# Two-layer decoder trunk on one core: the last two output units and every norm in halves of 272 tokens, first modulation steps interleaved with products, smaller first loads, a prefix scan three steps later

**Profile.** One profiled execution on the slowest core, in us unless ns is written; L12 is line 12 of the kernel. 1 busy time (PEld: TensorE's weight loads), 2 busy tenths in 40 slices (PEclk: granted clock), 3 DMA queues, 4 the chain that ended last, 5 costly groups with the idle time before them and its releaser, 6 DMA issues.

```text
span 3187.3 us, 54385 instructions
## 1 busy us (share of the span) xinstructions
PE 3128.8 (98%) x23612; PEld 2793.5 (88%) x23612; DVE 1168.0 (37%) x1979; ACT 823.9 (26%) x1215; POOL 138.4 (4%) x269
## 2 busy tenths in 40 slices
PE   8999999999999999999999999999998999999999
PEld 6999998877677899999999999988776878999999
DVE  3333334344432344333343333342544223443333
ACT  3221224232321122212222212242324212322121
POOL 0000000000411000000000000000003120000000
PEclk9999999999999999999999999999999999999999
DMA  6444432111348432333223444312022682322212
GB/s 246 151 173 156 159 131 93 68 53 40 101 155 272 143 121 90 139 142 115 85 80 138 168 172 149 131 54 93 29 75 64 205 282 89 128 80 87 100 70 78
DMA packets 118735, 390.85 MB, mean 123 GB/s; under 512 B 12784, under 2 KB 63312, under 8 KB 100320
## 3 DMA queue, kind: packets, MB, share of 16 engines
q1 hardware_dynamic: 100464, 338.36, 30.0%
q0 software_dynamic: 14432, 34.09, 3.1%
q10 hardware_dynamic: 3600, 14.91, 1.2%
HBM read 373.62 MB, written 13.69 MB: 122 GB/s over the span
## 4 chain that ended last, share of the span: by engine, by line
PE 86%; DMA 3%; issue 3%; DVE 3%; ACT 2%; POOLq 2%; POOL 1%; SPq 0%; ACTq 0%; DVEq 0%
PE g L839 77%; PE q L839 4%; PE tb L839 4%; DMA w<-in_w_up 2%; POOLq L805 1%; DMA area<-in_w_ada 1%; POOL area L806 1%; PE tb L842 1%; DVE w_lo L2003 1%; ACT area L1801 0%; DMA area<-in_cache_f 0%; ACT area L1807 0%; POOLq L806 0%; ACT w_hi L1498 0%; DVE area L1928 0%
## 5 line engine op out<-in xcount | busy, mean ns | idle before, releaser
L1498 ACT ACTIVATE w_hi<-w 128x1024 fp32r<-128x1024 f32 (+2 forms) x232 | 265.7, 1147 | 1232.9 <-PE g L839 908.6
L839 PE MATMUL g<-h_hi,w_hi 128*128 128x272 f32 x2688 | 560.6, 290 | 4.7 <-DVE w_lo L2003 4.0
L839 PE MATMUL g<-h_hi,w_lo 128*128 128x272 f32 x2688 | 556.1, 288 | 0.0
L839 PE MATMUL g<-h_lo,w_hi 128*128 128x272 f32 x2688 | 552.9, 287 | 0.0
L2003 DVE TENSOR_TENSOR w_lo<-w,w_hi 128x1024 fp32r<-128x1024 f32 (+2 forms) x232 | 309.6, 1336 | 491.8 <-ACT w_hi L1498 488.7
L839 PEld LDWEIGHTS g<-h_hi,w_hi 128*128 128x128 f32 x2688 | 421.5, 189 | 23.9 <-ACT area L1508 21.3
L839 PEld LDWEIGHTS g<-h_lo,w_hi 128*128 128x128 f32 x2688 | 420.8, 188 | 0.0
L839 PEld LDWEIGHTS g<-h_hi,w_lo 128*128 128x128 f32 x2688 | 420.3, 188 | 0.0
L839 PE MATMUL g<-h_hi,w_rest 128*128 128x272 f32 x1280 | 359.6, 289 | 0.0
L839 PE MATMUL g<-acts_hi,w_hi 128*128 128x272 f32 x1408 | 294.9, 291 | 0.7 <-issue 0.7
L839 PE MATMUL g<-acts_hi,w_lo 128*128 128x272 f32 x1408 | 291.5, 289 | 0.0
(11 more groups left out here) (305 smaller groups left out, 4354.2 us busy)
## 6 DMA issues: line engine op xcount, KB each, us to landing
w<-in_w_up SPq DMA_DIRECT2D x44, 2048.0 KB, 8.1
w<-in_w_ada SPq DMA_DIRECT2D x32, 2048.0 KB, 8.1
w<-in_w_in SPq DMA_DIRECT2D x16, 2048.0 KB, 8.6
w<-in_w_down SPq DMA_DIRECT2D x16, 1536.0 KB, 7.0
w<-in_w_gate SPq DMA_DIRECT2D x48, 512.0 KB, 5.6
w<-in_w_down SPq DMA_DIRECT2D x16, 1280.0 KB, 5.5
area<-in_cache_k SPq DMA_DIRECT2D x72, 256.0 KB, 4.1
area<-in_cache_v SPq DMA_DIRECT2D x72, 256.0 KB, 4.3
```

The source lines that it names most:

```text
L839: return pe.matmul(o, a, b, start=start, stop=stop, skip_group_check=True, **kw)
L1498: ac.activation(WH[i % 2][:, 0:n], W[place][:, o:o + n], ACT.Copy).then_inc(s_wh, 1)
```

**Starting point.**

| | before |
|---|---|
| median of 3 runs | 3190.87 us (3188.72 to 3192.12) |
| the profiled execution, its own time | 3189.03 us |
| its span, first to last instruction | 3187.3 us |
| TensorE busy | 3128.8 us (98%) |
| VectorE busy | 1168.0 us (37%) |
| ScalarE busy | 823.9 us (26%) |
| DMA, mean over the span | 123 GB/s |
| `keep_warm` products (`g<-cst`) | 190 instructions, 48.7 us of TensorE busy time |
| mean granted TensorE clock | 0.990 |

**Computes.**

```python
def rmsnorm(x, g):
    return x * lax.rsqrt(jnp.mean(x * x, axis=-1, keepdims=True) + EPS) * g

def modulated_norm(x, g, shift, scale):
    return rmsnorm(x, g) * (1 + scale[:, None]) + shift[:, None]

def half_ffn(x, mod, g, w_up, w_down):
    h = modulated_norm(x, g, mod[:, 0], mod[:, 1])
    a, b = jnp.split(h @ w_up, 2, axis=-1)
    return x + 0.5 * mod[:, 2][:, None] * ((jax.nn.silu(a) * b) @ w_down)

def trunk_layer(x, c, lw, token_mix):
    mod = (jax.nn.silu(c) @ w_ada + b_ada).reshape(c.shape[0], 3, 3, 1024)
    x = half_ffn(x, mod[:, 0], g_norm[0], w_ff_up[0], w_ff_down[0])
    h = modulated_norm(x, g_norm[1], mod[:, 1, 0], mod[:, 1, 1])
    ...   # h @ W_in feeds a gated MLP, a forgetting attention (paged cache) and an mLSTM
    x = x + mod[:, 1, 2][:, None] * merge_branches((ya, yb, yc), gates, w_branch, w_out)
    x = half_ffn(x, mod[:, 2], g_norm[2], w_ff_up[1], w_ff_down[1])
```

**Modification.**

- The last two units ahead of each of the five norms (`last_pair`) run half by half: both units' tokens 0 to 271, then both units' tokens 272 to 543. The sums, the root, its inverse and its spread are done once for each half, on 64 partitions each; the first half's stand between the products of the second half.
- The next projection's first two units (`first_pair`) take the new activations half by half too: all 8 blocks of the first half, then all 8 of the second. VectorE and ScalarE handle 272 or 240 prompt columns at a time (`value`, `low`), where it was 512. All `keep_warm` products at these norms go.
- At the start, modulation steps are taken in the order 0, 2, 1, 3, so that the shift and scale of feature blocks 0 to 3 come first; steps 1 and 3 (`behind_first_blocks`) stand behind the first products. Two modulation weights sit in other places, one of them in `w1`. X comes in two loads, the constants lose the row selectors in the first load, and the first 1 MB of the first up weights is asked for ahead of the third modulation weight.
- The six first stores of X ahead of each mixer move ahead of the load of a weight slot; the last two stay behind it.
- In the attention, the two parts of the prefix sum over the cached forget logs stand at steps 12 and 15 of 17, where they stood at 9 and 12.

```diff
-ADA_ORDER = [(0, i) for i in range(FIRST_ADA)] + [what for stage, what in STREAM if stage == "ada"]
+ADA_ORDER = [(0, 0), (0, 2), (0, 1), (0, 3)] + [what for stage, what in STREAM if stage == "ada"]
+
+
+def norm_order(n):
+
+    if n == 0:
+        return [(h, k) for q in range(2) for h in range(2) for k in range(4 * q, 4 * q + 4)]
+    return [(h, k) for h in range(2) for k in range(KD)]
...
+PAIR = KD - 2
+UPDATES = PAIR + 4
...
         TB = ctx.enter_context(nc.psum_tensor("tb", [P, 2, 512], F32))
-        SUMS = TB[:, 1, 300:300 + QT]
...
             sp.dma_start(CRAW, d["c"]).then_inc(s_c, 16)
-            for i in range(0, FIRST_ADA, 2):
-                sp.dma_start(WA[i], d["w_ada"][i]).then_inc(s_first[i], 16)
-            sp.wait_ge(s_first[1], 16)
+            sp.dma_start(WA[0], d["w_ada"][ADA_ORDER[0][1]]).then_inc(s_first[0], 16)
+            sp.dma_start(W[0][:, 0:2 * UP_BLOCK], d["w_up"][0][:, 0:2 * UP_BLOCK]).then_inc(s_up, 16)
+            sp.dma_start(WA[2], d["w_ada"][ADA_ORDER[2][1]]).then_inc(s_first[2], 16)
+            sp.wait_ge(s_first[2], 16)
...
+                    for k in range(PAIR):
+                        sp.wait_ge(s_xup, 3 * what[0] * UPDATES + k + 1)
+                        sp.dma_start(out["y"][:, k, :], X[:, k, :]).then_inc(s_xs[0], 16)
                 if i >= 2:
                     release(*STREAM[i - 2])
...
-                if parts(STREAM[i]) > 1:
+                if i == 1:
+                    sp.wait_ge(s_vec, FIRST_ADA)
+                if i == 0:
+                    sp.dma_start(W[0][:, 2 * UP_BLOCK:SLOT], d["w_up"][0][:, 2 * UP_BLOCK:SLOT]).then_inc(s_w[0], 16)
+                elif parts(STREAM[i]) > 1:
                     merge_step(i % 2, what[0], "abc".index(what[1][0]), int(what[1][1]), s_w[i % 2])
                 else:
                     src, n = source(stage, what)
...
                 for b in range(4):
-                    last = turn(TB[:, n % 2, b * P:(b + 1) * P], MR[:, n % 2, b * P:(b + 1) * P], ident)
+                    last = turn(to[:, n % 2, b * P:(b + 1) * P], MR[:, n % 2, b * P:(b + 1) * P], ident)
...
-            def norm_sums_behind(unit_done, ada_done):
-
-                for k in range(unit_done - 2 if unit_done < KD - 1 else KD - 3, unit_done - 1 if unit_done < KD - 1 else KD):
-                    if k == KD - 1:
-                        keep_warm(3)
-                    if k >= 0:
-                        norm_sum(k, ada_done)
-
-            def norm_roots(n, ada_done):
-
-                pe.wait_ge(s_ada, ada_done)
-                keep_warm(5)
-                pe.wait_ge(s_rsx, n + 1)
-                mm(TB[:, 0, :], ones, RS[:, 0:NP], True, True)
-                mm(TB[:, 1, 0:NS], ones, RS[:, NP:T], True, True).then_inc(s_rs, 1)
-                keep_warm(7)
+            def spread_roots(n, h):
+
+                r = slice(64 * h, 64 * h + 64)
+                pe.wait_ge(s_rsx, 2 * n + h + 1)
+                mm(TB[:, h, 0:HALF], ones[r], RS[r, h * HALF:(h + 1) * HALF], True, True).then_inc(s_rs, 1)
+
+            def last_pair(n, blocks, weights_of, of):
+
+                p, w = [None, None], [None, None]
+                for h in range(2):
+                    for r in range(2):
+                        if h == 0:
+                            p[r], w[r] = unit(), weights_of(r)
+                        for k in range(blocks):
+                            last = thirds(G[:, 2 * p[r] + h, 0:HALF], w[r](0, k), w[r](1, k), k, h, k == 0,
+                                          k == blocks - 1, of=of)
+                            if (h, r, k) == (1, 0, 3):
+                                norm_sum(KD - 1, 0, (0,))
+                            if (h, r, k) == (1, 0, 7):
+                                spread_roots(n, 0)
+                            if (h, r, k) == (1, 1, 4):
+                                norm_sum(KD - 2, 0, (1,))
+                        last.then_inc(s_unit if h else s_part, 1)
+                        if h == 0:
+                            norm_sum(PAIR - 2 + r, 0)
+                            if r == 1:
+                                norm_sum(KD - 2, 0, (0,))
...
+            def behind_first_blocks(q):
+
+                if q == 3:
+                    vectors(2)
+                if q == 4:
+                    features(2)
+                if q == 5:
+                    vectors(3)
+                if q == 6:
+                    features(3)
...
+            def first_pair(n, weights_of, rest):
+
+                p = [un.k % 2, (un.k + 1) % 2]
+                for q, (h, k) in enumerate(norm_order(n)):
+                    if q == (0 if n == 0 else KD):
+                        unit()
+                        unit()
+                    wait(hr)
+                    for r in range(2):
+                        last = thirds(G[:, 2 * p[r] + h, 0:HALF], weights_of(r, 0, k), weights_of(r, 1, k), k, h,
+                                      k == 0, k == KD - 1, of=(HH, rest))
+                        if (h, k) == (1, KD - 1):
+                            last.then_inc(s_unit, 1)
+                    if n and q == 1:
+                        norm_sum(KD - 1, 0, (1,))
+                    if n and q == 4:
+                        spread_roots(n, 1)
+                    if n == 0:
+                        behind_first_blocks(q)
 
...
+                            first_products(l, f)
                         for u in range(2 if i == 0 else 0, 4):
...
                         for u in range(2):
+                            if norm_next and m == DOWN_STEPS - 1:
+                                break
                             one(u % 2, blocks, AH, AL, first=acts if m == u == 0 else None)
-                            if part == 1 and (l + 1 < L or f == 0):
-                                norm_sums_behind(2 * m + u, ada_before(l, 1) if f == 0 else ada_before(l + 1, 0))
+                            if norm_next and 2 * m + u >= 2:
+                                norm_sum(2 * m + u - 2, ada_before(l, 1) if f == 0 else ada_before(l + 1, 0))
...
+            for h in range(2):
+                spread_roots(0, h)
+            keep_warm(2)
+            vectors(1)
+            keep_warm(2)
+            features(1)
+            keep_warm(3)
             for l in range(L):
-                norm_roots(3 * l, ada_before(l, 0))
                 ffn(l, 0)
-                norm_roots(3 * l + 1, ada_before(l, 1))
-
...
+                    if i >= 2:
+                        norm_sum(i - 2, ada_before(l, 1))
+
+                def out_weights(r):
+                    pieces = split_in(l, ("out", PAIR + r))
+                    return lambda i, k: pieces[i][:, k, :]
+
+                last_pair(3 * l + 2, KD, out_weights, (MTH, MTL))
                 ffn(l, 1)
 
...
+            def first_norm():
+
+                ac.wait_ge(s_up, 16)
+                for i in range(2):
+                    ac.activation(first_weights(0, 0, i)[0], W[0][:, i * UP_BLOCK:(i + 1) * UP_BLOCK],
+                                  ACT.Copy).then_inc(s_wh, 1)
+                rows(1)
+                for q in range(KD + 1):
+                    if q == KD:
+                        rows(3)
+                    hi_of_h(0, q)
+                    if q == 3:
+                        samples_hi(slice(0, 4))
+                    if q == 5:
+                        rows(2)
+                for q in range(KD + 1, 2 * KD):
+                    hi_of_h(0, q)
+                    if q == 11:
+                        samples_hi(slice(4, 8))
+                ac.wait_ge(s_w[0], LANDED[0])
...
+            def norm(n, then):
+
+                first, second = slice(0, HALF), slice(HALF, T)
+                square_of(KD - 2, first)
+                square_of(KD - 1, first)
+                roots(n, 0)
+                hi_of_h(n, 0)
+                square_of(KD - 2, second)
+                for q in range(1, 5):
+                    hi_of_h(n, q)
+                square_of(KD - 1, second)
+                hi_of_h(n, 5)
+                hi_of_h(n, 6)
+                roots(n, 1)
+                for q in (7, 8):
+                    hi_of_h(n, q)
+                samples_hi(slice(0, KD))
+                for q in range(9, 2 * KD):
+                    hi_of_h(n, q)
+                    if q in (10, 12):
+                        then((q - 10) // 2)
 
             def rows(n):
 
...
+                ac.dma_start(WA[i], d["w_ada"][ADA_ORDER[i][1]]).then_inc(s_first[i], 16)
+            ac.dma_start(cst[0:ROWS, CONST_ALL:], d["consts"][0:ROWS, CONST_ALL:]).then_inc(s_sel, 16)
             ac.wait_ge(s_c, 16)
             ac.wait_ge(s_eps, 1)
             ac.activation(COND[:, :, 0:C], CRAW, ACT.Silu, bias=ZERO[:, 0:1]).then_inc(s_cond, 1)
-            ac.wait_ge(s_x, 16)
+            root_table()
             for k in range(KD):
-                square_of(k)
-            roots(0)
-            for n in range(FIRST_ADA):
-                rows(n)
+                if k % 4 == 0:
```

(176 more changed lines are left out.)

181 lines of the change are left out of this document (77 added, 104 removed).

**Outcome.** New time over old: 0.9898, so faster.

| | before | changed |
|---|---|---|
| median | 3191.03 us (4 runs, 3188.72 to 3192.12) | 3157.28 us (4 runs, 3149.83 to 3163.12) |
| ratio | | 0.9898, 95% interval 0.9877 to 0.9919 |
| profiled execution: own time, span | 3189.03, 3187.3 us | 3163.12, 3161.5 us |
| mean granted TensorE clock in it | 0.990 | 0.991 |

The changed kernel is faster by 33.8 us, 1.0%. Its runs spread over 13 us and the profiled one is its slowest, so the two traces differ by only 25.9 us, and it is these 25.9 us that they can account for. TensorE reads 98% busy in both.

What follows compares the result with a forecast made beforehand. TensorE was taken to bound the kernel, with VectorE becoming the limit at the norms. Norms 18.6, next weights minus 2, start 6.5 and scan 4.5 sum to 27.6 us, so 3163 us, range 3150 to 3177.

Steps and rivals of the forecast that it cites:

- the norms: Five inner norms: in halves, most of the 10.6 us chain hides behind the second half; 18.6 us gained, minus 2.
- the start: Kernel start: first unit begins near 33 instead of 49.9 us, first pair ends near 55.5 instead of 62; 6.5 us.
- the scan: Attention: VectorE's 4.33 us wait for gathered pages goes, as they are there three steps later; 4.5 us gained.
- the chain of sum, root and inverse: Inner norms: 10.6 us from last unit to first useful product, mostly hidden behind 6.0 to 7.5 us of products.
- the next weights: Inner norms: the next weights' rests come behind VectorE's longer norm, costing about 0.4 us each, minus 2 in all.
- VectorE's end: Inner norms: VectorE ends some 25 us after the last pair's first half, against 30.5 or 28.4 before for TensorE.
- the end of the first pair: Kernel start: two modulation steps, VectorE's pace and the late last weight stretch the pair to near 55.5, instead of 62.
- the first useful product: Kernel start: the first unit begins near 33 us instead of 49.9, with one modulation step less to wait for.
- The way to the other side: Norms and start: without keep_warm, stalls lower the clock, 7 us at six places, 3205 us; slower by over 0.2%: 0.03.

**Why the time came out as predicted, and the shares did not.**

The forecast was 3163 us (3150 to 3177), 27.6 us less than 3190.9. Measured were 3157.3 us, 33.8 us less, and 25.9 us less in a second session with the same two kernels. Its total holds and its parts do not. It gave 16.6 us to the norms, 6.5 to the start and 4.5 to the scan; the two traces, 25.9 us apart, have 12.0, 1.5 and 12.4. The total is right by luck: two parts came out 4.6 and 5.0 us too large, and one 7.9 us too small.

**The largest single cause is the scan, and it was sized at about a third.** Between the two traces it gives nearly half of the gain (12.4 of 25.9 us), and the five norms most of the rest (12.0). The scan is the prefix sum of the attention over the forget logs of the cached pages, which now stands three steps later. With that move alone (two lines) the kernel took 3173.0 us where the kernel before took 3187.8, 14.8 us less; with everything else changed and the scan left where it was, it took 3175.7 us, 12.1 us less. The step that failed: the forecast took one wait of VectorE for the gathered pages (4.33 us) and counted it once. The same wait, 3.90 us, stood in the other layer, and each cost more than itself: the attention got 6.0 us (behind the wait of 3.90) and 6.6 us (behind that of 4.33) shorter. In the kernel before, VectorE waits 3.90 us, scans for 1.22 us, and only then makes the reciprocals that the next probabilities, transposes and products wait for. One attention step took 11.5 us where it takes 5.5 with the scan three steps later: TensorE was idle 3.8 us longer in it, and busy 2.2 us longer, as its granted clock fell to half (1.2 of 2.4 GHz) for 6.8 us just behind its wait of 4.4 us. With that move alone the 16 steps went from 72.3 and 72.9 us to 66.3 each. The list of waits of the kernel before had hinted at it: TensorE waited 22 times for ScalarE's copy of the transposes, over both layers, 21.9 us in all, the longest 4.8; after the change it is 15.2 us, the longest 1.2.

**The norms: mechanism right, size over-forecast by 4.6 of 16.6 us.** The forecast said that the chain of sum, root and inverse would slip behind the second half of the last pair (the last two units of the old projection), and that VectorE would then be late. The trace shows both. From the first half's end VectorE's last rest is done 25.6 us later behind a down projection and 24.8 behind an output projection (25 forecast for both), and the operations start every 0.41 us as estimated. The gain was put at 4.4 us a norm behind a down projection and 2.7 behind an output projection, less 0.4 for the next weights; that is 16.6 us. It was 3.1, 2.8, 3.1 and 1.5, 1.5 us, 12.0 in all. Two terms were mis-sized, VectorE's end and, at every norm, what stands behind it. The forecast's own figures leave 1.1 us for it behind a down projection (30.5 - 25 is 5.5, and the gain was put at 4.4) and 0.7 behind an output projection (3.4 and 2.7), without saying what they are, and 0.4 for the next weights. Measured, 1.6 to 1.9 us pass from the end of that rest to the third unit: TensorE finishes the last block, and ScalarE, whose table load takes 1.28 us, reads the finished unit (0.7 us) before its place can be used again. Of the 0.9 us missing at the first norm, 0.6 is VectorE's later end; behind an output projection VectorE ended early, and the 0.8 missing is the 1.9 us that followed, where 1.1 were allowed. With half of the columns taken out of ten of VectorE's operations at each norm, the norms became only 0.4 to 0.8 us shorter of the 1.4 taken out; at the first norm 0.9 us went into longer waits of VectorE for ScalarE and TensorE. So VectorE alone does not set them. How much an earlier table load would give was not run.

**The start: the step that failed is the end of the first pair.** Two of the four modulation steps now stand behind the first products, so the first useful product came 14.5 us sooner (17 forecast), but the third unit only 1.5 us sooner (6.5 forecast). The forecast put the end of the first pair (the first two units) at 55.5 us; it was at 58.3, and TensorE then waited another 2.4, for which the forecast had no term. The second four blocks can't be made before the last modulation step has gone through TensorE (44.25 to 46.2), ScalarE, the transposes and three VectorE operations, so VectorE began on them at 48.6 us, and had eight half blocks and the sample columns to make, until 57.0. ScalarE, behind its last rounding of activations, rounded two weight pieces (2.0 us), loaded its table at 58.45 and read the first unit at 59.95, and the 2.4 us were spent on that. The clock fell too: 0.87 over the 13.1 us in which TensorE was busy for 8.8, and 0.91 over the 18 us behind the third unit's start, where the kernel before had 1.00. With the two modulation steps ahead of the products again the third unit came at 62.2 us, against 60.7 and 61.7: the interleaving as such gives 0.5 to 1.5 us.

**The way to the other side did not come.** The forecast feared the clock, 7 us at each of six places, once the `keep_warm` products, whose result nobody reads, went. For the old layout the fear had the direction right: the kernel before without these filler products took 3204.4 us, 16.6 us more, the clock over the gap fell to 0.69 at the first norm, and the five norms grew by 2.0 to 3.0 us each, not 7. In halves the gap is filled with real products (10.1 us busy of 10.4), and the clock stays at 1.00 through all five norms; at the start, the sixth place, it did fall, as said. So the 38.5 us of filler that the change removes at the norms are not a gain: they covered a wait, and held the full clock for the products behind it. The Trainium skill says in "TensorE: Matmul & The Clock Gate", Part 1, that the throttled state is the default and activity releases it; the traces agree, with 0.69 granted over a gap in which TensorE was busy 3.6 of 11.1 us, and 1.00 over the same gap with 9.6 of 10.5.

**Halves cost a fixed part twice.** VectorE starts a 512-column operation every 0.66 us and a 272-column one every 0.41: 240 columns less save 0.25 us, about 1.04 ns a column, so 0.13 us of each operation does not shrink. A reciprocal of 136 columns takes 1.00 us on 64 partitions as on 128. The Trainium skill, "VectorE: DVE Perf Modes", in its section on the TRN2 errata, tells of a fixed extra time per instruction, which many small tiles pay each; the trace agrees that a part does not shrink, with these numbers. It is a part of why the gap of 10.5 us at a norm turned into a gain of only 3.1 us. At the first norm 7.4 us came back: 4.8 as more busy time of TensorE, mostly from sums and spreads that now stand between the products, and 2.6 as waits. How much of it the fixed part alone makes was not separated.

**The spread of the changed kernel.** Its eight runs lie between 3149.8 and 3164.4 us while the norms keep their length within 0.03 us between its two traces. The traces differ in how many stretches of 3.4 to 10.2 us are granted half the clock. The part of layer 1 between the norm and the attention, the same code in the kernel before and in the one with only the scan moved, took 318.6 us at a mean clock of 0.97 and 315.3 us at 0.98. What decides that was not tested, and so a difference of 3 us between two traces is not by itself an effect of the code.

**What to carry to other kernels.**

Before sizing the removal of a wait, look for it in every layer or iteration, and size it by the step it stretches (11.5 us against 5.5) and not by the waiting engine's row (3.9 us). A filled gap costs its whole length, but its filler is worth keeping until real work takes its place. When work is halved to overlap it, add up the fixed part of each operation on the engine that makes the halves: past the overlap it can become the new limit, and what every engine still has to do behind the last half comes out as the next wait. Check each part of a forecast against its own stretch, as errors of opposite sign can make a wrong sum look right.

**What the runs showed of the hardware.**

- Leaving out 75 products that nobody reads made the kernel slower by 0.47% (0.31 to 0.64): the granted clock fell to half for 10 to 14 us at each of five gaps of 11 us, and behind a wait in each attention for 13.7 us in place of 6.8.
- A wait of TensorE of 4.4 us in the attention was followed by 6.8 us at half the clock. The step with the wait took 11.5 us of which 7.1 were busy, against 5.5 and 4.9 at the full clock; the 18.1 us behind it were as long either way, with 17.0 busy against 16.1.
- VectorE's reciprocal of 136 float32 columns took 1.00 us on 128 partitions and 0.99 to 1.00 us on 64.
